# Feed-forward input product with the tokens stationary and the weights moving, and the hidden rows turned on TensorE

### Which function is being tuned?

```python
def rms_norm(x, g):
    xf = x.astype(jnp.float32)
    y = xf * lax.rsqrt(jnp.mean(xf * xf, axis=-1, keepdims=True) + EPS)
    return (y * g.astype(jnp.float32)).astype(x.dtype)

def hybrid_layer(x, w_in, w_o_attn, w_o_ret, w_out, q_gain, k_gain, g_mix, g_ffn, w_ffn_in, w_ffn_out):
    ...
    x = x + merged @ w_out
    h2 = rms_norm(x, g_ffn)
    g, u = jnp.split(h2 @ w_ffn_in, 2, axis=-1)
    return x + (jax.nn.silu(g) * u) @ w_ffn_out
```

### What was edited?

The first input product goes through `rows_block`. ScalarE takes the silu of the gate straight from PSUM with the norm's factor as its per-partition scale, VectorE multiplies up, its factor and the gate in one instruction per token tile, and the product has tokens on the partitions. One pair of blocks later TensorE turns it in eight transposes into banks 4 and 5, at the end of chunk 3, and ScalarE copies it into `hidden` at chunk 4; the last pair is turned within the first block of the output product. The turned scale of this norm, its matmuls, the low sums of this stage and GpSimd's product are gone. In the output product's first block the wait for the last two banks stands between the two halves of chunk 0.

```diff
--- before.py
+++ after.py
@@ -37,6 +37,7 @@
 FBLK = FF // 512
 A_HEADS = 8
 LATE = (0, 3, 4, 6)
+TURNED_SCALE = (0, 4, 6)
 HOSTED = 4
 R_HEADS = 4
 G_HEADS = 4
@@ -160,6 +161,8 @@
         lo_sum = area_d[:, 0:1024]
         gate_t = area_d[:, 1024:2048]
         up_t = area_d[:, 2048:3072]
+        gate_rows = area_d[:, 1024:2048].rearrange("p (t n) -> p t n", t=NT)
+        hid_rows = area_d[:, 2048:3072].rearrange("p (t n) -> p t n", t=NT)
 
         scale_row = big[:, FT * SEQ:(FT + 1) * SEQ]
         scale_diag = temp[:, 1536:1536 + SEQ]
@@ -394,7 +397,7 @@
                     for j in ((0, 1) if c < 0 else (c + 2,)):
                         if done <= j < KT // 2:
                             turn_group(u, src, j, 4 + j % 4, j // 2 + 1, max(0, j - 3))
-                    if u in LATE and c == CPB - 1:
+                    if u in TURNED_SCALE and c == CPB - 1:
 
                         pe.wait_ge(S(f"diag{u}"), 1)
                         pe.matmul(ps[:, 4, 0:SEQ], ones, scale_diag, start=True, stop=True).then_inc(S(f"scale{u}"), 1)
@@ -534,7 +537,7 @@
                             turn_group(3, resid, j, 4 + j, n - 1)
                 rows_block(base["out"] + n, n % 2, turned=None if n else S("turned2"), side=out_side, x=merged)
 
-            def feed_out(name, u, last_side=nothing):
+            def feed_out(name, u, last_side=nothing, first_side=nothing, rows_before=False):
                 b = base[name]
 
                 def one(i, blk, buf, start, stop):
@@ -543,14 +546,21 @@
                         if start and c == 0:
                             pe.wait_ge(acc_freed, b)
                         if start and c == 4:
-                            pe.wait_ge(acc_freed, b + 1)
+                            if rows_before:
+                                pe.wait_ge(S("hidden0"), FBLK + 1)
+                            else:
+                                pe.wait_ge(acc_freed, b + 1)
                         chunk_ready(blk, c, None, 0)
                         k = c % 4
                         for hc in range(2):
+                            if start and rows_before and c == 0 and hc == 1:
+                                pe.wait_ge(acc_freed, b + 1)
                             for t in range(NT):
                                 mm = rows_mm(ps[:, 4 * (c // 4) + 2 * hc + t, :], staged[:, buf, k, :, :], t, c,
                                              slice(hc * 512, hc * 512 + 512), start and k == 0, stop and k == 3)
                         mm.then_inc(split_used, 1)
+                        if start:
+                            first_side(c)
                         if stop:
                             last_side(c)
 
@@ -561,7 +571,22 @@
                 one(FBLK - 2, b + FBLK - 2, 1, False, False)
                 one(FBLK - 1, b + FBLK - 1, 0, False, True)
 
-            pairs("ff", 2 * FBLK, cols_block, first_side=turn_ahead(3, resid, 4), turned=S("turned3"))
+            def turn_hidden(i):
+
+                pe.wait_ge(acc_freed, base["ff"] + 2 * i + 3)
+                pe.wait_ge(S("hidden0"), i + 1)
+                for f in range(4):
+                    for t in range(NT):
+                        mm = pe.transpose(ps[:, 4 + f // 2, f % 2 * SEQ + t * P:f % 2 * SEQ + t * P + P],
+                                          hid_rows[:, t, f * P:f * P + P], ident)
+                mm.then_inc(S("hid_turn"), 1)
+
+            b = base["ff"]
+            rows_block(b, 0, turned=S("turned3"), side=turn_ahead(3, resid, 4))
+            rows_block(b + 1, 1)
+            with pe.Fori(1, FBLK) as i:
+                rows_block(b + 2 * i, 0, side=lambda c: turn_hidden(i - 1) if c == 3 else None)
+                rows_block(b + 2 * i + 1, 1)
 
             def turn_first(c):
 
@@ -569,7 +594,7 @@
                     for j in (2 * c - 8, 2 * c - 7):
                         turn_group(4, resid, j, j, c - 3)
 
-            feed_out("fo", 0, turn_first)
+            feed_out("fo", 0, turn_first, lambda c: turn_hidden(FBLK - 1) if c == 1 else None, True)
 
 
             pe.wait_ge(S("turned4"), KT // 4)
@@ -780,7 +805,6 @@
             def resid_cols(t, q):
                 return resid[:, t, q * 512:q * 512 + 512]
 
-            act.sem_inc(S("gate0"), 1)
             act.sem_inc(S("gate1"), 1)
             for name, at in (("norm_mix", 0), ("norm_ffn", 16), ("attn_pre_norm_2", 32), ("ffn_pre_norm_2", 48)):
                 act.dma_start(g_rows[at:at + 16, 0, :], a[name].rearrange("l (k d) -> (l k) d", d=P)).then_inc(S("gains_in"), 16)
@@ -904,6 +928,35 @@
                         stage(u, 0, 0)
                 return side
 
+            def feed_in_rows(first_side):
+                b = base["ff"]
+
+                def keep_hidden(i):
+
+                    act.wait_ge(S("hid_turn"), i + 1)
+                    act.activation(hidden[:, bass.ds(4 * i, 4), :], ps[:, 4:6, :].rearrange("p b (k t) -> p (b k) t", k=2), ACT.Copy)\
+                        .then_inc(S("hidden0"), 1)
+
+                def pair(i, side, side2=nothing):
+                    ahead(b + 2 * i, side)
+                    block_done(b + 2 * i)
+                    act.wait_ge(acc_freed, b + 2 * i + 1)
+                    for t in range(NT):
+                        ins = act.activation(gate_rows[:, t, :], ps[:, t, :], ACT.Silu, scale=late[:, t:t + 1])
+                    ins.then_inc(acc_freed, 1)
+                    ahead(b + 2 * i + 1, side2)
+
+                act_late = S("late3")
+                def first(k):
+                    first_side(k)
+                    if k == CPB - 1:
+                        act.wait_ge(act_late, 1)
+                pair(0, first)
+                pair(1, lambda k: keep_hidden(0) if k == 4 else None, first_stage(0))
+                with act.Fori(2, FBLK) as i:
+                    pair(i, lambda k: keep_hidden(i - 1) if k == 4 else None)
+                return keep_hidden
+
             def feed_in(name, gate, first_side, stage_u):
                 b = base[name]
 
@@ -918,13 +971,7 @@
                 with act.Fori(2, FBLK) as i:
                     pair(i, nothing)
 
-            def silu_gate(k, i):
-                if k == 1:
-                    act.wait_ge(S("gate_sum"), i + 1)
-                    act.wait_ge(S("hidden0"), i + 1)
-                    act.activation(up_t, gate_t, ACT.Silu).then_inc(S("gate0"), 1)
-
-            def feed_out(name, u, last, last_side):
+            def feed_out(name, u, last, last_side, first_side=nothing):
                 b = base[name]
 
                 def one(i, blk, buf):
@@ -952,8 +1000,8 @@
                         turn_group(4, j, j, hT, GAIN["pre2"])
                     squares(4, resid_cols, k - 4, 512, k - 3)
 
-            feed_in("ff", silu_gate, turn_ahead(3, GAIN["ffn"], 4, (3,)), 0)
-            feed_out("fo", 0, False, turn_first)
+            keep_hidden = feed_in_rows(turn_ahead(3, GAIN["ffn"], 4, (3,)))
+            feed_out("fo", 0, False, turn_first, lambda k: keep_hidden(FBLK - 1) if k == 2 else None)
 
 
             pairs("gqk", 2, lambda blk, par, i: low_sums(blk, par), first_side=turn_ahead(4, GAIN["pre2"], 4, (2, 3)))
@@ -1161,10 +1209,13 @@
                 if k == 5:
                     row_scale(u)
                     own(dve.tensor_scalar(late, rstd, DM ** 0.5, None, ALU.mult))
+                    if u not in TURNED_SCALE:
+                        dve.sem_inc(S(f"late{u}"), 1)
+                        return
                     for t in range(NT):
                         ins = dve.tensor_scalar(scale_diag[:, t * P:t * P + P], ident, late[:, t:t + 1], None, ALU.mult)
                     ins.then_inc(S(f"diag{u}"), 1)
-                if k == CPB - 1:
+                if k == CPB - 1 and u in TURNED_SCALE:
                     dve.wait_ge(S(f"scale{u}"), 1)
                     own(dve.tensor_copy(scale_row, ps[:, 4, 0:SEQ]))
                     dve.sem_inc(S(f"scaled{u}"), 1)
@@ -1408,15 +1459,32 @@
                     pair(i, nothing)
                 own.end(FBLK - 2)
 
-            def silu_sum(blk, i, nth):
-                dve.wait_ge(S("gate0"), i + 1)
-                own(add_low(blk, 0, nth, gate4))
-                dve.sem_inc(acc_freed, 1)
-                own(scaled(gate4))
-                dve.sem_inc(S("gate_sum"), 1)
-
-            feed_in("ff", 0, turn_ahead(3, GAIN["ffn"], 4), silu_sum, 3, lambda k, i: None, n_cols)
-            n_cols += 2 * FBLK
+            def feed_in_rows(first_side):
+                b = base["ff"]
+
+                def times_up(i, again=True):
+
+                    block_done(b + 2 * i + 1)
+                    dve.wait_ge(acc_freed, b + 2 * i + 2)
+                    if again:
+                        dve.wait_ge(S("hid_turn"), i)
+                    for t in range(NT):
+                        ins = dve.scalar_tensor_tensor(hid_rows[:, t, :], ps[:, 2 + t, :], late[:, t:t + 1], gate_rows[:, t, :],
```

(17 more changed lines are left out.)

### Where does the old version spend its time?

How to read it: one execution, slowest core, us unless ns; L and a number is a source line. 1 busy time by engine, 2 the same in 40 slices (tenths; PEclk the granted TensorE clock), 3 DMA queues, 4 the chain that set the end, 5 groups by cost and what they waited for, 6 DMA issues and landing times.

```text
span 2854.9 us, 38768 instructions
## 1 busy us (share of the span) xinstructions
PE 2773.0 (97%) x13929; PEld 2326.5 (81%) x13929; DVE 1662.2 (58%) x1672; ACT 1324.7 (46%) x1551; POOL 122.5 (4%) x71
## 2 busy tenths in 40 slices
PE   7999999999999999999999999999889999999997
PEld 6887777787888888888888888777778888888886
DVE  4557654555555555555554555577576666666544
ACT  4435555454445444444444444545454444444443
POOL 0000000000000000000000000021000000000000
PEclk9999999999999999999999999999999999999999
DMA  6555555565555666555655655644446655555554
GB/s 214 185 184 165 160 169 162 176 197 196 190 186 170 188 187 184 185 183 185 196 193 191 188 171 152 186 125 132 142 155 186 188 185 184 184 186 191 194 193 140
DMA packets 233318, 508.57 MB, mean 178 GB/s; under 512 B 15765, under 2 KB 18037, under 8 KB 232212
## 3 DMA queue, kind: packets, MB, share of 16 engines
q1 hardware_dynamic: 231792, 500.36, 55.8%
q0 software_dynamic: 1312, 7.07, 0.7%
q10 hardware_dynamic: 132, 0.03, 0.0%
HBM read 505.31 MB, written 2.10 MB: 178 GB/s over the span
## 4 chain that ended last, share of the span: by engine, by line
PE 90%; DVE 5%; ACT 3%; issue 1%; DMA 1%; DVEq 0%; SPq 0%; ACTq 0%
PE ps L328 30%; PE ps L329 15%; PE ps L336 14%; PE ps L338 14%; PE ps L337 14%; DVE wlo L1097 2%; ACT whi L703 1%; PE ps L387 1%; DMA raw<-w_in 1%; PE ps L607 1%; DVE temp L1508 0%; DVE big L1506 0%; PE ps L420 0%; ACT big L771 0%; PE ps L483 0%
## 5 line engine op out<-in xcount | busy, mean ns | idle before, releaser
L1097 DVE TENSOR_TENSOR wlo<-raw,whi 128x1024 fp32r<-128x1024 f32 x952 | 1194.7, 1257 | 1115.9 <-ACT whi L703 1106.0
L703 ACT ACTIVATE whi<-raw 128x1024 fp32r<-128x1024 f32 x952 | 1008.5, 1060 | 1441.6 <-PE ps L338 721.0
L328 PE MATMUL ps<-hT,whi 128*128 128x512 f32 x3728 | 1324.8, 400 | 20.3 <-DVEq L1170 8.5
L329 PE MATMUL ps<-hT,wlo 128*128 128x256 f32 x3728 | 1049.3, 281 | 0.0
L328 PEld LDWEIGHTS ps<-hT,whi 128*128 128x128 f32 x3728 | 703.2, 189 | 197.3 <-DVEq L1170 10.1
L329 PEld LDWEIGHTS ps<-hT,wlo 128*128 128x128 f32 x3728 | 707.3, 190 | 0.0
L336 PE MATMUL ps<-whi,hT 128*128 128x512 f32 x1088 | 439.8, 404 | 12.9 <-DVE big L1609 7.2
L338 PE MATMUL ps<-whi,hT 128*128 128x512 f32 x1088 | 426.6, 392 | 0.0
L337 PE MATMUL ps<-wlo,hT 128*128 128x512 f32 x1088 | 425.8, 391 | 0.0
L336 PE MATMUL ps<-whi,split_e 128*128 128x512 f32 x832 | 325.5, 391 | 3.7 <-DVE resid L1324 3.7
L338 PE MATMUL ps<-whi,split_e 128*128 128x512 f32 x832 | 324.3, 390 | 0.0
(11 more groups left out here) (220 smaller groups left out, 1039.7 us busy)
## 6 DMA issues: line engine op xcount, KB each, us to landing
raw<-w_ffn_in SPq DMA_DIRECT2D x352, 512.0 KB, 3.5
raw<-w_in SPq DMA_DIRECT2D x304, 512.0 KB, 3.6
raw<-w_ffn_out SPq DMA_DIRECT2D x176, 512.0 KB, 4.0
raw<-w_o_ret SPq DMA_DIRECT2D x32, 512.0 KB, 4.7
raw<-w_out SPq DMA_DIRECT2D x32, 512.0 KB, 4.6
raw<-w_o SPq DMA_DIRECT2D x32, 512.0 KB, 3.6
raw<-w_o_attn SPq DMA_DIRECT2D x16, 512.0 KB, 4.4
resid<-x SPq DMA_DIRECT2D x2, 1024.0 KB, 7.2
```

The source lines that it names most:

```text
L328: pe.matmul(acc, whi[:, c % SLOTS, f], hT[:, kt, :, :], start=(kt == 0), stop=False)
L329: mm = pe.matmul(acc[:, 0:SEQ], wlo[:, c % SLOTS, f], hT[:, kt, 0, :], start=False, stop=(kt == KT - 1))
L703: act.activation(whi[:, c % SLOTS, :], raw[:, c % SLOTS, :], ACT.Copy).then_inc(hi_ready, 1)
L1097: dve.tensor_tensor(wlo[:, c % SLOTS, :], raw[:, c % SLOTS, :], whi[:, c % SLOTS, :].bitcast(F32), ALU.subtract).then_inc(lo_ready, 1)
```

### How long did it take before?

| | before |
|---|---|
| time, median of 3 runs (lowest to highest) | 2855.87 us (2848.84 to 2858.39) |
| span of the profiled execution | 2854.9 us |
| TensorE, matmuls | 2773.0 us busy, 97% of the span |
| TensorE, weight loads (overlap the matmuls) | 2326.5 us, 81% |
| VectorE | 1662.2 us, 58% |
| ScalarE | 1324.7 us, 46% |
| GpSimd | 122.5 us, 4% |
| mean granted TensorE clock | 0.992 of full speed |
| chain of waits, by engine | TensorE 90%, VectorE 5%, ScalarE 3% |
| HBM | 505.31 MB read, 178 GB/s over the span |

### What was expected?

TensorE, busy 97% of the span, was taken as the bound; -19.4 + 9.6 - 2.1 - 0.7 - 1.4 + 0.5 = -13.5 us took 2855.9 to 2842.4, stated as 2843 us for possible overlap, range 2835 to 2851.

### Faster or slower?

The kernel needs nearly the same time, 0.27% less.

The kernel takes 2846.21 us (median of 20 runs, 2837.39 to 2853.97) against 2855.52 us before (median of 20, 2846.66 to 2861.81): 9.3 us less, a ratio of 0.9973 with a 95% interval of 0.9963 to 0.9984.

What follows compares the result with a forecast made beforehand.

Steps and rivals of the forecast that it cites:

- Turning the hidden rows: First input product: eight added TensorE transposes for each of 11 block pairs, 0.87 us a turn, +9.6 us, no wait expected.
- The rate of the matmuls: First input product: with weights moving, chunks start 2.72 us apart instead of 2.83, over 176 chunks, -19.4 us.
- The rival that each turn would stall for 1.4 us: Product, transposes and eviction chain across three engines; 11 stalls, 15 us, eat the gain: 2857 us; no separate chance given.
- The stalls removed: TensorE: turned scale's stall gone, -2.1 us; its two matmuls, -0.7; wait for all banks at the stage's start, -1.4.
- The new wait for two banks at the start of the output product: Output product's start: TensorE newly waits for banks 2 and 3, put at +0.5 us.

### Why was the prediction right, and where its sizes were off?

**The main cause.** TensorE gives each block of the first input product in 21.76 us instead of 22.61 (chunks 2.72 us apart instead of 2.83), 22 times: 18.7 us less. Turning the hidden rows gives 10.0 us of it back, stalls that are gone bring 4.7, and a new wait at the start of the output product with a slow stretch behind it costs 4.3. So the cost per column fell. About half of that fall comes from fewer matmuls: with the weights still moving, but a 512-column matmul split in two so that a block has 128 again, a block took 22.29 us and the kernel 2858.2 us, as much as before the change. The other half is a slower pace of the old form, whose reason is open. That lighter side engines made the gain is ruled out: the kernel with the split matmuls had them too and gained nothing, and with the tokens moving, the stall removed, and the scale products and GpSimd's product left out, the input product lost only 3.2 us and its chunks stayed 2.82 us apart.

**How 0.85 us a block comes about.** A block streams 49,152 columns in either form, 20.48 us at 2.4 GHz, the clock granted in these stretches (1.00 from 950 to 1350 us in both kernels). With the weights moving 96 matmuls take 21.76 us: 13.3 ns each beyond their columns. With 128 matmuls the same price makes 22.18 us, and 22.19 is the quicker of two paces at which the loop with the tokens moving is seen in these traces. The other is 22.61 us, and the three profiles that have tokens moving in the first input product and whole matmuls all show that one. So 0.43 us of each block are the 32 matmuls saved, and 0.42 us are the slower pace, which the form with the weights moving never showed. The first half is borne out both ways round: 32 more matmuls a block with the weights moving cost 0.52 us (0.43 by the price), and 60 more with the tokens moving gave 23.01 us a block (22.98 by the price, though only 0.40 above the slower pace from which that kernel started). Streams of matmuls of one length kept to the price, and where lengths of 512 and 256 columns mix, blocks took up to 0.43 us more; that the mixing does it was not tested, and why the slower pace exists isn't known. The Trainium skill, page "TensorE: Matmul & The Clock Gate", section "Back-to-back issue gap", has a gap of N/2.4 + 2.5 ns for a single matmul, and about 131 ns a matmul at 512 columns in a stream with weight loads. Neither agrees here: each matmul had its own weight load, and 512 columns took 226.7 ns. The measurement decides.

**The rate of the matmuls, chunks 0.11 us closer together, 176 times, predicted -19.4 us:** right, 18.7 us by the block times. The forecast took it from two neighbouring splits in each form, rounded to 0.01 us, and gave no reason for the difference. Part of this is luck: its rows are of one execution, with the old form at its slower pace. At 22.19 us a block the same difference would have been 22 x 0.43 = 9.5 us, less than the turns cost; none of the three profiles shows this product at that pace.

**Turning the hidden rows, eight transposes for each of 11 pairs of blocks, predicted +9.6 us:** right. A turn costs 0.91 us in the loop, 10.0 us for the 11, and TensorE does not wait at it; with one transpose instead of eight it costs 0.15. The rival that each turn would stall for 1.4 us doesn't show: four chunks are distance enough.

**The stalls removed, for the norm's scale turned by a matmul, for its two matmuls, and for free banks at the stage's start, predicted -2.1, -0.7 and -1.4 us:** right. Without the turned scale the stage was 3.2 us shorter with the old form, and the 1.5 us at the stage's start are gone. The rate, ten turns and the scale make 18.7 - 9.1 + 3.2 = 12.8 us for the stage, and 12.65 were measured.

**The new wait for two banks at the start of the output product, predicted +0.5 us: this is the term that was mis-sized.** The product's first chunk took 5.68 us instead of 2.72, and with the slow stretch behind it the stage lost 4.3 us beside its turn. The forecast gave its 0.5 us without a working. TensorE waits there for VectorE's product of gate and up, and ahead of that product in VectorE's program stood the split of the next block's fourth chunk, which in turn waits for ScalarE's half, which can start only when TensorE frees the slot with its last matmul: 1.06 + 1.23 + 1.40 us in a row, against 1.4 us of matmuls ready to cover it. Putting the product ahead of that split brought the wait from 2.4 to 0.6 us and the stage down by 3.9 us. Besides, soon after the idle time came matmuls 0.43 us apart instead of 0.23:

```profile
1381.00:1386.00 5.00, 4.49 (x13) 3.58 (x14) 1.68 (x2) 1.06 (x1) 0.00 (x0) 0.67 0.30 107
```

This is the busy time of TensorE, its weight loads, VectorE, ScalarE and GpSimd in the changed kernel from 1381 to 1386 us, then the granted clock, the DMA share and GB/s. The clock is 0.67 on the mean, so part of the stretch ran at 1.2 GHz, at a price of about 1.6 us. The kernel with the split matmuls had the same 2.4 us wait and again a slow stretch behind it (0.66 from 1388 to 1393 us). It isn't certain to follow: the kernel with one transpose instead of eight had the wait too, and its clock stayed at 1.00, with the output product 1.6 us shorter beyond the saved transposes:

```profile
1371.00:1376.00 5.00, 4.04 (x18) 3.35 (x19) 2.10 (x3) 1.06 (x1) 0.00 (x0) 1.00 0.33 113
```

The Trainium skill, page "TensorE: Matmul & The Clock Gate", section "What's actually happening", has exactly these two levels and a clock that is set by how busy TensorE has been. The first of these two traces agrees with that; in the second the same wait left the clock at full speed.

**The sum.** -13.5 us were forecast from the rows, 9.0 us are found in the stretches that the change touches, and 9.3 us by the medians. The wait and its slow stretch cost 4.3 us, 3.8 more than forecast, and that is nearly all that is missing; the rate brought 0.7 us less and the turns cost 0.4 more, the stalls brought 0.5 more. The time, 2846.2 us against a forecast of 2843, lies inside the range; the gain, 0.27%, is just short of the 0.3% to which most of the chance was given.

### What carries over to other kernels?

When matmuls follow each other without a gap, count the instructions as well as the columns: here each one cost 13.3 ns beyond its columns, and the operand order that needs 96 instead of 128 for the same columns won 0.43 us a block, 0.86 a pair. But the result then came out the wrong way round and had to be turned for 0.91 us a pair, so the count alone only paid for the turning; the net gain came from the old form's slower pace and from the stalls that went. Where a wait moves to a stage's edge, read the whole queue of the engine that ends it: splits made ahead for the next block stood before the one instruction that TensorE needed.

### What did the runs show of the hardware beyond that?

The loop with the tokens moving has two paces, and keeps one through a stage. ScalarE's splits in the second layer's feed-forward input product, which still has the tokens moving in every kernel, first in the kernel before, then in the changed kernel with VectorE's last product put ahead of the next block's split:

```profile
2301.49 1.06 ACT L703 ACTIVATE whi<-raw 128x1024 fp32r<-128x1024 f32 x1 [1.77 <-PE ps L329]
...
2304.32 1.06 ACT L703 ACTIVATE whi<-raw 128x1024 fp32r<-128x1024 f32 x1 [1.77 <-PE ps L329]
```

```profile
2301.30 1.06 ACT L728 ACTIVATE whi<-raw 128x1024 fp32r<-128x1024 f32 x1 [1.71 <-PE ps L332]
...
2304.08 1.06 ACT L728 ACTIVATE whi<-raw 128x1024 fp32r<-128x1024 f32 x1 [1.71 <-PE ps L332]
```

2.83 and 2.78 us a chunk, with the same code in this loop, each split released by TensorE, and the granted clock at 1.00 from 2200 to 2550 us in both. Five of eight profiles show 22.61 us a block in this loop and three 22.19, and none anything between. The kernel's very first loop of this form took 22.61 us in seven profiles and 22.19 in one. Over the 20 steady blocks of the input product that is 8.4 us, about as much as the change is worth. The times fit it, without showing it: of 23 runs of the kernel before, five lie between 2841.9 and 2848.1 us and the other 18 between 2854.3 and 2861.8; the six with the product put ahead lie at 2835.5 to 2837.4 and at 2844.5 to 2847.7. What sets the pace wasn't found. It makes 1.9 us of the 3.9 us that the two profiled executions, before and after, differ by outside the change: the second layer's projections ran at the quicker pace before and at the slower one after. Another 1.8 us were lost ahead of the first input product, where the execution after has two more stretches at 1.2 GHz.
